# Splitting weights two slices per instruction, and leaving two of eight up-projection slices whole

### Which function is being tuned?

```python
def conv_ffn(h, w_up, conv_w, conv_b, w_down):
    u = h @ w_up
    up = jnp.pad(u, ((0, 0), (1, 1), (0, 0)))
    u = up[:, :-2] * conv_w[0] + up[:, 1:-1] * conv_w[1] + up[:, 2:] * conv_w[2] + conv_b
    gate, val = jnp.split(u, 2, axis=-1)
    return (jax.nn.silu(gate) * val) @ w_down
...
    out, ak, av, st_f, st_b = mixer(h, w_in, b_gate, q_g, k_g, ml_g, w_out, attend, latent, st_f, st_b)
    x = x + g1 * out
    h = rmsnorm(x, norm2_g) * (1 + sc2) + sh2
    x = x + g2 * conv_ffn(h, w_up, conv_w, conv_b, w_down)
```

### Which lines change?

From the out-projection on, one instruction splits two slices (128 x 1024). In the mixer five pairs are split ahead in place of nine single slices: high on VectorE, low on GpSimd. Of each block of eight slices in the up-projection the last two (`WHOLE`) are not split: TensorE multiplies the raw float32 slice with a plain float32 copy of the normed activations (`h2_whole`, written by one more ScalarE instruction for each of two columns). The split ring of the late stages has 10 slots in the mixer and 14 in `finish` (19 before), memory that only late stages use is allocated there, and the raw ring grows to 26 slots (18 before).

```diff
-S, S_LATE = 9, 19
-R, R_LATE = 12, 18
+S, S_MIX, S_END = 9, 10, 14
+R, R_END = 12, 26
+WHOLE = (KT - 2, KT - 1)
...
+def whole(i):
+
+    return UP_AT <= i < DOWN_AT and (i - UP_AT) % KT in WHOLE
+
+
+LATE_PAIRS = [i for i in range(OUT_AT, SPLITS, 2) if not whole(i)]
...
+    def wait_late(self, eng, q):
+
+        self.wait_raw(eng, ("w", LATE_PAIRS[q]))
+        if LATE_BEFORE[q] is not None:
+            eng.wait_ge(self.released, LATE_PAIRS[LATE_BEFORE[q]] + 2)
+        return self.late_pair(q)[0], self.raw_at(PLACE["w", LATE_PAIRS[q]], 2)
+
+    def late_act(self, act, pairs):
+
+        for q in pairs:
+            act.activation(*self.wait_late(act, q), ACT.Copy).then_inc(self.late_hi, 1)
+
+    def late_low(self, eng, pairs):
+
+        for q in pairs:
+            eng.wait_ge(self.late_hi, q + 1)
+            hi, lo = self.late_pair(q)
+            eng.tensor_tensor(lo, self.raw_at(PLACE["w", LATE_PAIRS[q]], 2), hi.bitcast(F32), ALU.subtract).then_inc(self.late_lo, 1)
...
-        PRE = range(OUT_AT, OUT_AT + S)
+        PRE = range(S_MIX // 2)
...
-        PRE_FROM = 10
+        PRE_TURNS = (11, 12, 13, 15, 17)
...
-                if PRE_FROM <= n < PRE_FROM + S:
-                    w.dve(dve, [PRE[n - PRE_FROM]])
+                if n in PRE_TURNS:
+                    dve.tensor_copy(*w.wait_late(dve, PRE_TURNS.index(n))).then_inc(w.late_hi, 1)
...
-                    w.wait_low(pe, i)
                     if b == 0:
                         pe.wait_ge(h2_lo, k + 1)
-                    for c in range(4):
-                        mm = rank(banks[b % 2], i, c, h2[:, k, :, :], k == 0, k == KT - 1)
+                    if whole(i):
+                        raw = w.wait_raw(pe, ("w", i))
+                        for c in range(4):
+                            mm = pe.matmul(banks[b % 2][:, c, 0:OWN], raw[:, c * P:(c + 1) * P], h2_whole[:, WHOLE.index(k), :], start=False, stop=(k == KT - 1))
+                    else:
+                        w.wait_low(pe, i)
+                        for c in range(4):
+                            mm = rank(banks[b % 2], i, c, h2[:, k, :, :], k == 0, False)
...
+                if k in WHOLE:
+                    act.activation(h2_whole[:, WHOLE.index(k), :], xn[:, k, :], ACT.Identity, bias=modc[:, m:m + 1]).then_inc(h2_set, 1)
...
-            w.dve(dve, EARLY[:KT])
+            w.late_low(dve, EARLY[:4])
             dve.wait_ge(w.released, OUT_AT + KT)
             gated(x1, range(4), banks[0], G1, x1_done, xo)
-            gated_by_columns(x1, banks[1], G1, x1_done, xo, x1_cols, OUT_AT + 2 * KT, lambda k: w.dve(dve, after_column(k)))
+            w.late_low(dve, EARLY[4:6])
+            gated_by_columns(x1, banks[1], G1, x1_done, xo, x1_cols, OUT_AT + 2 * KT)
...
-                w.dve(dve, next_slices(b)[:HALF])
+                w.late_low(dve, next_pairs(b)[:2])
                 sides(b)
-                w.dve(dve, next_slices(b)[HALF:])
+                w.late_low(dve, next_pairs(b)[2:])
```

More of the change, by code:

```diff
@@ L114, with pair_slots, late_turn @@
 DOWN_AT = UP_AT + UP_BLOCKS * KT
[L117 to L128, removed]
+def pair_slots(pairs, grow):
+    slot, before, fresh, oldest, made = [], [], [], [], 0
+    for q in range(pairs):
+        for at, n in grow:
+            if q == at:
+                fresh.extend(range(made, n))
+                made = n
+        before.append(None if fresh else oldest.pop(0))
+        slot.append(fresh.pop(0) if fresh else slot[before[q]])
+        oldest.append(q)
+    return slot, before
+def whole(i):
+    return UP_AT <= i < DOWN_AT and (i - UP_AT) % KT in WHOLE
+LATE_PAIRS = [i for i in range(OUT_AT, SPLITS, 2) if not whole(i)]
+def late_turn(i):
+    return LATE_PAIRS.index(i - i % 2)
+RAW_END = (PLACE["w", OUT_AT + S_MIX] + R) // 2
+PAIR_SLOT, PAIR_BEFORE = pair_slots((len(STREAM) + 1) // 2, ((0, R // 2), (RAW_END, R_END // 2)))
+LATE_SLOT, LATE_BEFORE = pair_slots(len(LATE_PAIRS), ((0, S_MIX // 2), (S_MIX // 2, S_END // 2)))
 def mod_at(part, k):
@@ L141, in mod_turn, with early_on_pool @@
     return (MOD_ON_TENSOR if b in MOD_ON_TENSOR else MOD_ON_VECTOR).index(b)
[L144 to L149, removed]
+def early_on_pool(i):
+    return i % 2 == 1 and i < GATE_N + KT
 def count(which, i, value=True):
@@ L174, in __init__, with early, late @@
         self.raw = ctx.enter_context(nc.sbuf_tensor("raw_slices", [P, R, BLK], F32))
+        sem = lambda name: ctx.enter_context(nc.semaphore(name))
+        self.raw_in = [sem(f"raw_in{j}") for j in range(R_END // 2)]
+        self.mod_used, self.mod_taken = sem("mod_used"), sem("mod_taken")
+        self.hi_act = sem("hi_act")
+        self.lo_dve, self.lo_pool = sem("lo_dve"), sem("lo_pool")
+        self.late_hi, self.late_lo = sem("late_hi"), sem("late_lo")
+        self.released = sem("released")
+        self.more = ExitStack()
+        self.loaded = 0
+    def early(self, nc, ctx):
         self.hi = ctx.enter_context(nc.sbuf_tensor("high_slices", [P, S, BLK], F32R))
         self.lo = ctx.enter_context(nc.sbuf_tensor("low_slices", [P, S, BLK], F32R))
[L177 to L183, removed]
+    def late(self, nc):
+        more = self.more.enter_context
+        self.late_parts = [[more(nc.sbuf_tensor(name, [P, S_MIX, BLK], F32R)) for name in ("late_high_slices", "late_low_slices")]]
     def grow(self, nc, ctx):
-        self.raw_more = ctx.enter_context(nc.sbuf_tensor("more_raw_slices", [P, R_LATE - R, BLK], F32))
-        self.hi_more = ctx.enter_context(nc.sbuf_tensor("more_high_slices", [P, S_LATE - S, BLK], F32R))
-        self.lo_more = ctx.enter_context(nc.sbuf_tensor("more_low_slices", [P, S_LATE - S, BLK], F32R))
+        self.raw_more = ctx.enter_context(nc.sbuf_tensor("more_raw_slices", [P, R_END - R, BLK], F32))
+        self.late_parts.append([ctx.enter_context(nc.sbuf_tensor(name, [P, S_END - S_MIX, BLK], F32R)) for name in ("more_high_slices", "more_low_slices")])
     def raw_at(self, place, n=1):
@@ L195, in raw_at, with late_pair @@
         return ring[:, at:at + n, :] if n > 1 else ring[:, at, :]
+    def late_pair(self, q):
+        at = 2 * LATE_SLOT[q]
+        (hi, lo), at = (self.late_parts[0], at) if at < S_MIX else (self.late_parts[1], at - S_MIX)
+        return hi[:, at:at + 2, :], lo[:, at:at + 2, :]
     def parts(self, i, cols=slice(0, BLK)):
-        at = SPLIT_SLOT[i]
-        return (self.hi[:, at, cols], self.lo[:, at, cols]) if at < S else (self.hi_more[:, at - S, cols], self.lo_more[:, at - S, cols])
+        if i < OUT_AT:
+            return self.hi[:, i % S, cols], self.lo[:, i % S, cols]
+        hi, lo = self.late_pair(late_turn(i))
+        return hi[:, i % 2, cols], lo[:, i % 2, cols]
     def load(self, sp, until):
@@ L205, in load @@
             q = self.loaded
-            before = 2 * q - (R if 2 * q < RAW_LATE else R_LATE)
-            for e in STREAM[max(before, 0):max(before + 2, 0)]:
-                if e[0] == "w":
+            before = PAIR_BEFORE[q]
+            for e in [] if before is None else STREAM[2 * before:2 * before + 2]:
+                if e[0] == "w" and whole(e[1]):
+                    sp.wait_ge(self.released, e[1] + 1)
+                elif e[0] == "w":
                     self.wait_low(sp, e[1])
@@ L222, in wait_low @@
     def wait_low(self, eng, i):
[L223 to L233, removed]
-        else:
-            eng.activation(self.parts(i)[0], raw, ACT.Copy).then_inc(self.hi_act, 1)
@@ L237, in low @@
[L237 to L243, removed]
+        if i >= OUT_AT:
+            eng.wait_ge(self.late_lo, late_turn(i) + 1)
+        else:
+            pool = early_on_pool(i)
+            eng.wait_ge(self.lo_pool if pool else self.lo_dve, count(early_on_pool, i, pool))
@@ L245, in act, with low @@
     def act(self, act, slices):
         for i in slices:
-            if not high_on_vector(i):
-                self.high(act, i)
+            raw = self.wait_raw(act, ("w", i))
+            if i >= S:
+                act.wait_ge(self.released, i - S + 1)
+            act.activation(self.parts(i)[0], raw, ACT.Copy).then_inc(self.hi_act, 1)
+    def low(self, eng, i):
+        eng.wait_ge(self.hi_act, i + 1)
+        hi, lo = self.parts(i)
+        return eng.tensor_tensor(lo, self.raw_at(PLACE["w", i]), hi.bitcast(F32), ALU.subtract)
@@ L250, in dve @@
     def dve(self, dve, slices):
         for i in slices:
[L252 to L255, removed]
+            if not early_on_pool(i):
+                self.low(dve, i).then_inc(self.lo_dve, 1)
     def pool(self, pool, slices):
         for i in slices:
-            if low_on_pool(i):
-                self.low(pool, i)
+            if early_on_pool(i):
+                self.low(pool, i).then_inc(self.lo_pool, 1)
@@ L309, in project @@
         cols, mats, modc = keep["cols"], keep["mats"], keep["mod"]
+        w.early(nc, ctx)
         space = right.enter_context(nc.sbuf_tensor("tokens", [P, TT * (MW + MH * HD)], F32, side="right"))
@@ L1031, in mix @@
```

(38 more changed lines are left out.)

### What did one profiled run look like?

How to read it: one execution, slowest core, us unless ns; L and a number is a source line. 1 busy time by engine, 2 the same in 40 slices (tenths; PEclk the granted TensorE clock), 3 DMA queues, 4 the chain that set the end, 5 groups by cost and what they waited for, 6 DMA issues and landing times. The chain is left out here.

```text
span 534.6 us, 7961 instructions; the slowest of 8 cores (528.0 to 534.6 us)
## 1 busy us (share of the span) xinstructions
PE 476.5 (89%) x2881; PEld 399.9 (75%) x2881; DVE 376.1 (70%) x722; ACT 254.8 (48%) x490; POOL 83.5 (16%) x57
## 2 busy tenths in 40 slices
PE   0879899999999999999998768658979999999997
PEld 0234588888889988887886545348979999998997
DVE  2439798756889746601999423553779999999993
ACT  3634350450027643512324342332668878888760
POOL 0014150000001012203320000334000313132200
PEclk9978799999999999999999985877979999999999
DMA  7997749132757934402201223225938777677741
GB/s 229 327 280 225 245 118 313 62 112 93 251 176 231 322 119 154 149 12 67 103 8 68 85 83 116 83 72 182 325 127 326 257 240 248 231 230 247 223 166 47
DMA packets 26184, 92.90 MB, mean 174 GB/s; under 512 B 2836, under 2 KB 3732, under 8 KB 25632
## 3 DMA queue, kind: packets, MB, share of 16 engines
q1 hardware_dynamic: 25264, 90.41, 51.3%
q10 hardware_dynamic: 720, 1.45, 1.1%
q0 software_dynamic: 160, 0.52, 0.3%
HBM read 90.41 MB, written 1.96 MB: 173 GB/s over the span
## 5 line engine op out<-in xcount | busy, mean ns | idle before, releaser
L242 DVE TENSOR_TENSOR low_slices<-raw_slices,high_slices 128x512 fp32r<-128x512 f32 x89 | 57.8, 699 | 8.9 <-ACT high_slices L235 8.7
L235 ACT ACTIVATE high_slices<-raw_slices 128x512 fp32r<-128x512 f32 x94 | 54.4, 624 | 8.1 <-PE pj_unit L269 3.3
L813 DVE SCALAR_TENSOR_TENSOR pj_mod_acc<-raw_slices,keep_csilu,pj_mod_acc 128x512 f32<-128x512 f32 x56 | 42.6, 761 | 12.4 <-DMA raw_slices<-in_stream 6.7
L269 PE MATMUL fi_acc<-fi_h,more_high_slices 128*128 128x296 f32 x172 | 45.6, 354 | 2.1 <-DVE fi_h L1719 2.1
L269 PE MATMUL fi_acc<-fi_h,high_slices 128*128 128x296 f32 x180 | 45.2, 341 | 0.0
L1534 POOL TENSOR_TENSOR fi_g<-fi_gx,fi_g 128x296 fp32r<-128x296 f32 x11 | 25.5, 2314 | 110.9 <-ACT fi_g L1663 110.9
L266 PE MATMUL fi_acc<-fi_h,low_slices 128*128 128x148 f32 x180 | 41.5, 235 | 1.3 <-DVE low_slices L242 1.3
L242 DVE TENSOR_TENSOR more_low_slices<-raw_slices,more_high_slices 128x512 fp32r<-128x512 f32 x59 | 37.2, 686 | 6.7 <-ACT more_high_slices L235 3.4
L1229 PE MATMUL mx_singles<-values,mx_kw 128*74 128x64 f32 x192 | 20.9, 277 | 23.2 <-ACT keep_heads L1311 21.0
L266 PE MATMUL fi_acc<-fi_h,more_low_slices 128*128 128x148 f32 x172 | 40.5, 240 | 0.7 <-DVE more_low_slices L242 0.7
L242 POOL TENSOR_TENSOR low_slices<-raw_slices,high_slices 128x512 fp32r<-128x512 f32 x14 | 23.2, 1665 | 114.0 <-DVE high_slices L233 76.8
(11 more groups left out here) (308 smaller groups left out, 1314.0 us busy)
## 6 DMA issues: line engine op xcount, KB each, us to landing
raw_slices<-in_stream SPq DMA_DIRECT2D x129, 512.0 KB, 5.9
more_raw_slices<-in_stream SPq DMA_DIRECT2D x22, 512.0 KB, 5.2
tokens<-in_xT SPq DMA_DIRECT2D x4, 1024.0 KB, 12.6
mx_bias<-in_bias SPq DMA_DIRECT2D x16, 222.0 KB
fi_x<-in_x_own SPq DMA_DIRECT2D x1, 592.0 KB, 5.1
mx_state<-in_start SPq DMA_DIRECT2D x1, 516.0 KB, 4.6
out_new_state<-mx_state SPq DMA_DIRECT2D x1, 516.0 KB
out_new_v<-values SPq DMA_DIRECT2D x1, 512.0 KB
```

Of the source, the lines that this page charges most:

```text
L235: eng.activation(self.parts(i)[0], raw, ACT.Copy).then_inc(self.hi_act, 1)
L242: eng.tensor_tensor(lo, self.raw_at(PLACE["w", i]), hi.bitcast(F32), ALU.subtract)\
L269: mm = pe.matmul(out, a[0], b, start=first, stop=last)
L813: dve.scalar_tensor_tensor(out=to, in0=raw, scalar=csilu[:, k:k + 1], in1=to, op0=ALU.mult, op1=ALU.add).then_inc(w.mod_used, 1)
```

### What were the times without the change?

| what | value |
|---|---|
| time, median of 3 runs | 534.94 us (533.53 to 553.55) |
| time of the profiled execution | 536.41 us |
| span of its slowest core (core 1) | 534.6 us |
| spans of all cores | 528.0 to 534.6 us |
| mean granted TensorE clock, by core | 0.946 to 0.955 |
| TensorE matmul busy | 476.5 us (89%) |
| VectorE busy | 376.1 us (70%) |
| ScalarE busy | 254.8 us (48%) |
| GpSimd busy | 83.5 us (16%) |
| read from HBM | 90.41 MB, 173 GB/s over the span |

### Did it help?

New time over old: 1.0106, so slower.

| | before | after |
|---|---|---|
| time, median of 4 runs | 535.32 us | 540.82 us (539.95 to 541.45) |
| ratio after to before, 95% interval | | 1.0106 [1.0088, 1.0124] |
| span of the profiled execution, slowest core | 534.6 us | 537.9 us |
| VectorE busy on that core | 376.1 us | 355.9 us |
| ScalarE busy on that core | 254.8 us | 239.3 us |

A forecast was written before the change was run, and what follows sets the result against it. TensorE was taken to set the time from the second norm on, held up by VectorE's low halves. Terms: -3.5 (low parts) - 1.8 (norm) + 0.5 (plain products) + 0.3 (copies) = -4.5 us, giving 530.4 us, range 524.0 to 535.0.

The forecast's parts named there:

- the forecast gain: MLP: fewer low parts on VectorE win back 3.5 us of TensorE's lost time.
- What bounds the stage: From the second norm on, TensorE sets the time; 35 matmuls, about 4.3 us, were lost behind VectorE's low halves.
- so a block of the up-projection needs 3.8 us of lows instead of 5.4. That removes most of the 4.3 us: Up-projection: VectorE's low parts shrink, a pair taking 1.25 us; of TensorE's 4.3 us lost, 3.5 us come back.
- Plain fp32 products: Unsplit slices on TensorE: records 0.126 us apart, 1.01 us a slice against 0.99 split; 22 slices cost about 0.5 us more.
- The rival: Plain fp32 products can't hide their weight loads, 0.19 us apart: 11.5 us more, about 541 us; slower by over 2%: 0.06.
- The norm: Second norm: two lows ahead of the out-projection's last columns run earlier; 1.5 to 2 us off the path, summed as -1.8.
- extra copies: Second norm: additional copies of its two last columns give back some 0.3 us.
- Before the out-projection little changes: Stages ahead of the out-projection: hardly any change, no term in the sum.
- The larger raw ring: Buffer for raw slices: only lets transfers run ahead, no term in the sum.

### Why was the prediction wrong?

A gain of 4.5 us, to 530.4, was forecast, in a range of 524.0 to 535.0; the kernel lost 5.5 us at the median, 535.32 to 540.82.

**The main cause is a new wait between VectorE and ScalarE in each block of the up-projection.** VectorE was told to make two pairs' low parts ahead of the convolution's side taps, while ScalarE makes only one pair's high part ahead of centring, its own part of the convolution (the middle tap). So VectorE stands 1.94 us in every block, its taps come late, and ScalarE's silu and next block wait for the taps. The block stayed at 8.87 us where TensorE needs 7.95, so the forecast gain did not come, and the MLP took 143.9 us for 140.8. With one pair ahead of the taps on VectorE, and nothing else changed, the block took 7.95 us, the MLP 135.4 us instead of 143.9, and the kernel 532.08 us: 0.6% faster than before the change, where the change is 1.1% slower. This wait is the cause in the MLP; another 1.9 us were lost in the mixer, and their cause stays open.

Point by point:

- *What bounds the stage* was right: TensorE sets the pace and VectorE's low parts make it run dry. The forecast took 4.3 us as lost; with the order mended the MLP takes 5.3 us less than before the change (140.8 to 135.4), so at least that much was to be had.
- *The step that failed* is "so a block of the up-projection needs 3.8 us of lows instead of 5.4. That removes most of the 4.3 us". The sizes were nearly right: a pair took 1.22 us against the estimated 1.25, and the eight single low parts had taken 2 x 2.49 = 4.98 us rather than 5.4. The Trainium skill, "VectorE: DVE Perf Modes", section "The TRN2 errata — SBUF-src ops pay a fixed extra latency per instruction", gives (N + 151) / 0.96 ns for an fp32 `tensor_tensor` add. For 1024 elements that makes 1.224 us, an estimate from it, and the trace agrees with 1.22 for the subtraction. What was wrong is the inference from work to time. VectorE was nearly full before, so its sum of work was its block, 8.84 us; after, its work is 8.87 - 1.94 = 6.93 us, but the block is a loop through two engines' program orders, and 1.94 us of it are a wait. No row shows a reason why the two blocks should come out nearly equal; it is taken as chance. The program shows the mismatch: `late_act(act, next_pairs(b)[:1])` on ScalarE stands against `late_low(dve, next_pairs(b)[:2])` on VectorE, where before both engines had half of a block's slices ahead.
- *Why the MLP became slower and not merely equal*, when the block is as long as before (8.87 and 8.84 us): up to the tenth of eleven blocks both kernels take the same 92.2 us from the norm on. The last two blocks prepare slices of the down-projection, which are all split, so VectorE has four pairs there instead of three, little less work than before the change, and the 1.94 us wait besides. Each of the two took 1.2 us longer than before (10.01 us for 8.83, and 9.34 for 8.15), on every core, and TensorE stood 0.29 and 1.27 us for their low parts. That is 2.4 of the 3.1 us; the rest lies in the down-projection behind them.
- *Plain fp32 products* were forecast at 0.126 us a record and took 0.125; with the order mended a block of six split and two whole slices takes 7.95 us, which is 6 x 0.99 + 2 x 1.00. The rival, weight loads that show and 0.19 us a record, did not come. That its price, a time of about 541 us, is nearly what was measured is an accident.
- *The norm* was forecast at -1.8 us, with 0.3 given back by extra copies. Out-projection and norm took 22.3 us for 23.4. Of that, only 0.6 us came off the path that was meant, from the last matmul of the out-projection to the first scaling (5.66 to 5.04 us); kernels with the same code here took 22.3 to 23.0 us. So the term was too large: two low pairs still stood ahead of the last four columns on every core.
- *"Before the out-projection little changes"* was wrong by about 1.9 us: the attention stretch of the mixer took 75.8 us for 73.9, and 75.8 to 76.5 in kernels with the same mixer. Splitting four pairs ahead instead of five left it at 75.7, casts at other turns of the mixer gave 75.3, single slices 75.2. Its cause stays open.
- *The larger raw ring* was called neutral. With 18 slots for split slices instead of 14 and 18 for raw ones instead of 26 the kernel took 540.77 us, so the two sizes together make no difference that shows.

### What carries over to other kernels?

When an engine with work to spare hands parts to another, compare the two program orders item by item: a consumer that asks for item two ahead of the point at which its producer makes it can turn saved work into a wait. Here 1.9 us less work in a block became a wait of 1.94 us. A block's time is the longest loop through the engines' orders, and busy sums bound it only from below. A cheap check after such a change is the distance between two executions of one instruction: if it has not shrunk with the work, look in the timeline for an idle time that has a new releaser.

### What did the runs show of the hardware?

VectorE and GpSimd held each other up. In the mixer of the changed kernel VectorE's multiply-add of 128 x 512 took 0.73 us alone and 2.63 us beside GpSimd's low part of a pair (timelines of one core: VectorE in the changed kernel, with one row of the kernel before at the end, then GpSimd in the changed kernel):

```profile
337.83 0.73 DVE L1451 SCALAR_TENSOR_TENSOR keep_o_gate<-raw_slices,keep_csilu,keep_o_gate 128x512 f32<-128x512 f32 x1
...
344.61 2.63 DVE L1451 SCALAR_TENSOR_TENSOR keep_o_gate<-raw_slices,keep_csilu,keep_o_gate 128x512 f32<-128x512 f32 x1
...
344.19 1.55 DVE L1405 SCALAR_TENSOR_TENSOR keep_o_gate<-raw_slices,keep_csilu,keep_o_gate 128x512 f32<-128x512 f32 x1
```

```profile
343.82 2.88 POOL L304 TENSOR_TENSOR late_low_slices<-raw_slices,late_high_slices 128x1024 fp32r<-128x1024 f32 x1 [7.81 <-DVE late_high_slices L1478]
```

The multiply-add ends at 347.24 us, 0.54 us after GpSimd's instruction at 346.70: by the 0.73 us that it takes alone, it got going when GpSimd was nearly done. GpSimd's own low part took 2.88 us here and 2.34 at the end of the mixer, where VectorE stood idle. In the kernel before, with a low part of 128 x 512 beside it, the multiply-add took 1.55 us. The Trainium skill says in "GPSIMD Engine Reference", section "8. Key points", that GpSimd shares its SBUF interfaces with VectorE and contends with its instructions that have two SBUF inputs; the trace agrees, the multiply-add having two SBUF tiles as inputs. The hold grew with the width of GpSimd's instruction, from 1.55 - 0.73 = 0.82 us to 2.63 - 0.73 = 1.90. How much of it reached the time is not shown: with single slices in the mixer again the attention stretch took 75.2 us for 75.8, a difference no larger than that stretch scatters.
